# Loads, high parts and low parts of the first phase's weight slices in another order, in a hybrid decoder layer

### Which function is being tuned?

```python
mod = silu(c) @ ada_w + ada_b                    # conditioning: c has 9 rows, ada_w is 2048 x 6144
shift, scale, gate = split(mod, 3)
h = rmsnorm(x, g_pre) * (1 + scale) + shift      # normalized, shifted and scaled input
z = h @ w_in                                     # a_x, a_g, q, k, v, b_g: 2048 x 8192
y_a = pool_mixer(...)  ;  y_b = retention(rotary(q), rotary(k), v)
gates = sigmoid(h @ w_merge + b_merge)           # 2048 x 4096
out = rmsnorm((g_a * (y_a @ w_a_proj) + g_b * (y_b @ w_b_proj)) @ w_out, g_post)
y = x + gate * out
```

### Which lines change?

SyncE's queue in the first phase: each round's four conditioning slots were issued together and then two slices; now two slots, a slice, two slots, a slice. The load of `cnt_t` moves from behind the gates' store to just behind `trig_t`. ScalarE makes the high part of slice 2p before `ada_copy(p)` and not after it. On VectorE, the pieces of slice 2p - 1's low part stand ahead of `take_sum` of slice 2p - 2 and not behind it; all three pieces of slice 2p's low part stand directly behind `normalize(p)`, ahead of `take_sum(2p - 1, 0)`, where they were spread around `low_h(p)`; and slice 0's low part comes ahead of `make_h(0)`. No instruction is added or removed, and TensorE's order is the same.

```diff
-            def load_ada(p):
-                for s in range(4):
+            def load_ada(p, slots):
+                for s in slots:
                     u = 4 * p + s
...
             for p in range(8):
-                load_ada(p)
+                load_ada(p, (0, 1))
                 load_slice(2 * p)
+                load_ada(p, (2, 3))
                 load_slice(2 * p + 1)
             for c in range(3):
                 load(0, c)
             sp.dma_start(trig_t[:, :, :], trig).then_inc(trig_in, 16)
+            sp.dma_start(cnt_t[:, :, :], cnt_in).then_inc(trig_in, 16)
             sp.dma_start(hc[:, :], headc[0]).then_inc(head_in, 16)
             load(0, 3)
             load(0, 4)
             sp.wait_ge(sig_ready, FIRST)
             sp.dma_start(gates_dram, gate_sig[:, :, :]).then_inc(gates_out, 16)
-            sp.dma_start(cnt_t[:, :, :], cnt_in).then_inc(trig_in, 16)
             sp.dma_start(s_t[:, :, :], sret[0]).then_inc(state_in, 16)
...
             for p in range(8):
+                split_slice(2 * p)
                 ada_copy(p)
-                split_slice(2 * p)
                 split_h(p)
                 split_slice(2 * p + 1)
...
             normalize(0)
-            make_h(0)
             for n in range(3):
                 split_slice(0, n)
+            make_h(0)
             low_h(0)
             for p in range(1, 8):
                 for n in range(3):
+                    split_slice(2 * p - 1, n)
                     take_sum(2 * p - 2, n)
-                    split_slice(2 * p - 1, n)
                 normalize(p)
+                for n in range(3):
+                    split_slice(2 * p, n)
                 take_sum(2 * p - 1, 0)
                 make_h(p)
                 take_sum(2 * p - 1, 1)
-                split_slice(2 * p, 0)
                 low_h(p)
-                split_slice(2 * p, 1)
                 take_sum(2 * p - 1, 2)
-                split_slice(2 * p, 2)
             for n in range(3):
+                split_slice(15, n)
                 take_sum(14, n)
-                split_slice(15, n)
```

### What did one profiled run look like?

The page is one execution under the profiler, slowest core; times in us unless marked ns, Lnnn a source line. Parts: engine busy times, 40 slices in busy tenths (PEclk is TensorE's granted clock), DMA queues, the critical chain, the costliest instruction groups (busy, mean ns, idle before and its releaser), DMA issues.

```text
span 969.6 us, 18710 instructions
## 1 busy us (share of the span) xinstructions
PE 922.6 (95%) x7794; PEld 883.4 (91%) x7794; DVE 537.0 (55%) x755; ACT 417.3 (43%) x518; POOL 54.9 (6%) x38
## 2 busy tenths in 40 slices
PE   4798989899999999999999999999999999999997
PEld 1677778899999999999999999999999999999997
DVE  3555553476666766667666555445543544446664
ACT  4213135365465655645545434433533333344330
POOL 0000000001101010110103112000000000000000
PEclk9989999999999999999999999999999999999999
DMA  9998947648586585856865565567767576645535
GB/s 374 409 377 337 379 175 271 212 154 291 184 303 215 185 307 162 320 194 218 288 220 194 192 195 181 174 244 233 290 257 280 201 263 255 258 156 186 185 131 179
DMA packets 43321, 233.48 MB, mean 241 GB/s; under 512 B 9088, under 2 KB 14080, under 8 KB 17792
## 3 DMA queue, kind: packets, MB, share of 16 engines
q1 hardware_dynamic: 43264, 232.64, 66.2%
HBM read 218.78 MB, written 13.84 MB: 240 GB/s over the span
## 4 chain that ended last, share of the span: by engine, by line
PE 85%; DVE 8%; DMA 3%; issue 2%; ACT 1%; SPq 0%; DVEq 0%; ACTq 0%
PE bank L412 23%; PE bank L413 22%; PE bank L414 22%; PE bank L461 3%; PE bank L386 3%; DVE w_lo L992 3%; PE bank L463 2%; PE bank L462 2%; DVE s_t L1132 2%; PE bank L396 2%; DMA ada_ring<-ada 1%; DVE w_lo L1007 1%; DMA raw<-stream 1%; DMA cnt_t<-cnt_in 1%; PE bank L584 1%
## 5 line engine op out<-in xcount | busy, mean ns | idle before, releaser
L412 PE MATMUL bank<-h_hi,w_hi 128*128 128x264 f32 x1344 | 387.0, 288 | 7.7 <-DVE w_lo L992 7.5
L413 PE MATMUL bank<-h_lo,w_hi 128*128 128x264 f32 x1344 | 381.7, 284 | 0.0
L414 PE MATMUL bank<-h_hi,w_lo 128*128 128x264 f32 x1344 | 381.2, 284 | 0.0
L992 DVE TENSOR_TENSOR w_lo<-raw,w_hi 128x2048 fp32r<-128x2048 f32 x123 | 281.5, 2288 | 152.9 <-PE bank L414 146.0
L412 PEld LDWEIGHTS bank<-h_hi,w_hi 128*128 128x128 f32 x1344 | 253.9, 189 | 13.4 <-ACT work L738 6.4
L413 PEld LDWEIGHTS bank<-h_lo,w_hi 128*128 128x128 f32 x1344 | 254.1, 189 | 0.3
L414 PEld LDWEIGHTS bank<-h_hi,w_lo 128*128 128x128 f32 x1344 | 252.8, 188 | 0.0
L674 ACT ACTIVATE w_hi<-raw 128x2048 fp32r<-128x2048 f32 x124 | 237.2, 1913 | 30.7 <-PE bank L414 18.5
L461 PE MATMUL bank<-h_hi,w_hi 128*128 128x264 f32 x192 | 63.1, 329 | 18.8 <-DVE w_lo L1007 13.6
L412 PE MATMUL bank<-yb_hi,w_hi 128*128 128x264 f32 x256 | 73.2, 286 | 0.4 <-DVE w_lo L992 0.4
L412 PE MATMUL bank<-m_hi,w_hi 128*128 128x264 f32 x256 | 72.7, 284 | 0.0
(11 more groups left out here) (180 smaller groups left out, 1142.3 us busy)
## 6 DMA issues: line engine op xcount, KB each, us to landing
raw<-stream SPq DMA_DIRECT2D x124, 1024.0 KB, 4.9
ada_ring<-ada SPq DMA_DIRECT2D x32, 1024.0 KB, 11.6
gate_ring<-ada SPq DMA_DIRECT2D x16, 1024.0 KB, 6.5
raw<-first_w SPq DMA_DIRECT2D x16, 768.0 KB, 9.9
s_t<-sret SPq DMA_DIRECT2D x8, 1024.0 KB, 5.4
v_all<-v_dram SPq DMA_DIRECT2D x8, 1024.0 KB, 6.6
nret_s<-s_t SPq DMA_DIRECT2D x8, 1024.0 KB, 8.2
x_t<-xT SPq DMA_DIRECT2D x1, 2112.0 KB, 7.7
```

The source lines that it names most:

```text
L412: pe.matmul(out, wh[:, cols], hi[:, k, :], start=(k == 0), stop=False)
L413: pe.matmul(out, wh[:, cols], lo[:, k, :], start=False, stop=False)
L414: mm = pe.matmul(out, wl[:, cols], hi[:, k, :], start=False, stop=(k == depth - 1))
L992: dve.tensor_tensor(lo, raw[:, c % 3, :], hi.bitcast(f32), ALU.subtract).then_inc(lo_ready, 1)
```

### How fast was the old version?

| what | value |
|---|---|
| time, median of 3 runs | 969.23 us (969.15 to 970.47) |
| the profiled execution's own time | 971.4 us |
| its span, first to last instruction | 969.6 us |
| TensorE matmuls busy | 922.6 us, 95% of the span |
| VectorE, ScalarE busy | 537.0 us, 417.3 us |
| mean granted TensorE clock | 0.987 of full speed |
| moved by DMA | 233.48 MB, mean 241 GB/s |

### What happened to the run time?

New time over old: 0.9732, so faster.

| | before | changed |
|---|---|---|
| median | 969.61 us (4 runs, 969.15 to 970.47) | 943.67 us (4 runs, 943.0 to 944.58) |
| profiled execution, its span | 971.4, 969.6 us | 943.0, 941.2 us |

The ratio is 0.9732, with a 95% interval of 0.9715 to 0.9749: 25.9 us less. The forecast was 942.7, from a sum of -26.5. The two profiled executions lie further apart, 28.4 us: the one of the kernel before, at 971.4 us, lies above all four of its timed runs, and the one of the changed kernel is the fastest of its four. e8 looks into the first.

What follows compares the result with a forecast made beforehand. TensorE, busy 95% of the span, was taken as the bound, leaving only its idle time and clock. Terms -12.5 - 1.1 - 9.2 - 6.2 + 2.5 gave -26.5 us: 942.7 from 969.23, 8-in-10 range 940.5 to 950.

Steps and rivals of the forecast that it cites:

- The stalls, -12.5 and -1.1: First phase: TensorE's low-part waits go, -12.5 us ahead of even slices in seven rounds, -1.1 ahead of slice 15.
- rival (a): Part of the stalls remains, thin `low_h` margin or DMA lead: 4 to 7 us in all, about 948; chance 0.18.
- ScalarE: High part of even slices, made before `ada_copy`, is ready some 3 us before VectorE's pieces want it.
- The clock, -9.2: Six slow even slices on TensorE return to full clock once the idle goes: 6 times (6.23 - 4.70), -9.2 us.
- rival (b): TensorE's clock falls all the same, from recurring narrow-tile conditioning matmuls: price 9.2 us, 951.9; chance 0.08.
- The table, -6.2: Head 0: earlier `cnt_t` removes the third unit's 4.5 us wait and 1.7 us of low clock, -6.2 us.
- The start, +2.5: TensorE's first slice starts at 31.8 us, not 29.33: slice 0's load ahead +1.87, VectorE's pieces ahead +0.6.
- A round of 13.4 us: First phase: TensorE's round without idle and at full clock, 4.70 + 8.73 us.
- The transfers: First phase: DMA takes 13.7 us a round at 420 GB/s; its lead falls from 6 to 4.5 us and holds.
- Rival (c): DMA bounds the first phase at 360 GB/s, so the gain is only 11.5 us: 957.7; chance 0.04.
- Rival (d): Slower: late slice loads hold `ada_copy` on ScalarE, at a rate below 331 GB/s; 976.6 at 315; chance 0.03.

Runs made afterwards that it cites:

- e8: The kernel before, unchanged, run once more for a second profile: profiled execution 972.33 us, span 970.5.
- e4: Changed kernel with only VectorE's pieces of the even slices put back around `low_h`: 966.61 us, ratio 0.996.
- e5: Changed kernel with the pieces of the odd slices' low parts back behind `take_sum` of the same pair: 944.76 us, ratio 0.9728.
- e6: Changed kernel with ScalarE's high part of the even slices back behind `ada_copy`: 957.28 us, ratio 0.9859.
- e1: Kernel before with only the load of `cnt_t` moved to just behind `trig_t`: 963.91 us, ratio 0.9928.
- e7: Changed kernel with round 0 in the old order on SyncE, ScalarE and VectorE, later rounds as changed: 942.13 us, ratio 0.97.
- e3: Changed kernel with SyncE's old order in the phase, four conditioning slots and then two slices: 942.37 us, ratio 0.9711.
- e9: Changed kernel with the start as before, and slices 3 to 15 loading only their first half: 940.1 us, ratio 0.9686.
- e10: Changed kernel with slices 3 to 15 loading only their first half, 384 KB: 943.83 us, ratio 0.9727.

### Why was the prediction right?

**The stalls, -12.5 and -1.1.** Right. The waits are gone, and e4 and e5 bring back just these two amounts, 12.5 and 1.1 us, each with its own piece of the order. But the margin that rival (a) doubted was not the 0.5 us of the forecast. I had measured it to the end of the odd slice's last matmul (60.24 in the round shown, 0.36 us behind `low_h`), and the next matmul starts 0.16 us before that end. With 0.17 to 0.20 us from `low_h`'s end to TensorE, where a matmul that waits takes 0.15, there was next to nothing to spare. That rival (a) stayed out is partly luck.

**ScalarE.** Right as a condition: e6 shows that VectorE's new order without it gives back 12.3 us.

**The clock, -9.2.** Right in kind: e4 has the low stretches back with the idle, and the changed kernel has none from 36 us to the phase's end, so rival (b) falls. The size is slightly off. The prediction puts the six slow stretches all at 6.18 to 6.25 us; two of them took 6.11 and 6.15, and less 4.70 each the six make 8.9. It is also that of one run: e1 has five slow slices and 7.1 us. What decides whether the clock falls behind such an idle stays open.

**The table, -6.2.** 7.0 alone (e1), 5.9 taken back (e2).

**The start, +2.5.** In the profiled pair 31.98 - 29.33 = 2.65. Against e7, which differs from the changed kernel in the start only, it is 3.65. The step had left out TensorE's clock: between slots 1 and 2 TensorE is idle for 2.76 us now, the clock then stands at 0.50, and the matmuls that sum the squares of x take 1.25 us where e1, e3 and e7 show 0.71. The stretch in the changed kernel and in e7:

```profile
21.00:23.00 2.00, 1.95 (x17) 0.68 (x17) 0.00 (x0) 0.00 (x0) 0.00 (x0) 0.50 1.06 439
```

```profile
21.00:23.00 2.00, 0.93 (x6) 0.52 (x4) 1.14 (x1) 1.65 (x3) 0.00 (x0) 1.00 1.03 426
```

With the old start both occur: the first slice comes at 28.33 and 28.43 (e7, e1) behind 0.71 us, and at 29.33, 29.44 and 29.16 (the first profile, e8, e9) behind 1.25 or 1.23. With the new start all six traces have 1.25. So the new start costs 2.5 to 3.7 us by which of the two the old one takes, and the forecast's 2.5 fits the pair that I had before me. (The clock column of the first profile reads 1.00 there, where e8 reads 0.54 and 0.61 over the same durations; in the first profile it cannot be relied on that early.)

**A round of 13.4 us.** It is 13.22. I had joined two pieces with an idle between them, and so kept what a matmul takes longer behind an idle and the overlap that is lost there, 0.2 us a round. The sum of the terms has no such part either: from round 1's conditioning matmuls to head 0 the kernel before takes 157.30 - 35.85 = 121.45 us and the changed one 135.68 - 38.30 = 97.38, which is 24.1 less where the terms gave 22.8. These 1.3 us made the kernel faster than forecast.

**The transfers.** Rival (c) falls: the queue ran at 418 GB/s in full rounds, and e10 shows that nothing waits for it. By the 360 of the rival or the 358 of the Trainium skill ("DMA: Bandwidth & Descriptors", Bandwidth) a round of 5.77 MB could not have been shorter than 16 us; the trace does not agree with that figure, for one core alone. (The same section of the Trainium skill gives 358 as what a core gets when both cores of a pair stream, and this kernel runs on one core; the prediction left that out.) But the lead that I had put at 4.5 us in round 7 was 1.4: the last slot landed at 118.80 us and not at 117.0, since slots land 13.97 us apart from round to round (21.01 to 118.80) and not 13.7, and TensorE took it at 120.24 and not at 121.5. ScalarE already stood 0.45 us for slice 14's load. e7 starts 3.65 us earlier and runs out of this lead. Rival (d), with its rate of 331 GB/s, never came near.

In all, -20.3 was forecast up to head 0 (157.3 - 20.3 is 137.0; the prediction writes 137.3) and -21.6 came in the profiled pair, -6.2 behind it and -6.8 came; by medians -26.5 and -25.9. Of the 2.5 us between the profiled pair's difference and the medians', 1.8 are the first profile above its median and 0.7 the changed kernel's profile below its own. That is spread from run to run, whose cause stays open. The mechanism is thus the forecast one; that the total comes within 1 us is in part luck, since the sizes of the clock, the start and the rounds are each off by some tenths to 1 us and partly cancel.

### What carries over to other kernels?

When an engine that works in the order of the code idles for another's result, and then does late some work whose input was ready long ago, move that work into the hole. But look one engine back: its input must be made earlier too, or half of the gain is lost (e6). A semaphore that joins two tables binds the reader to the later one; see what stands ahead of it in the queue. And once compute no longer waits, compare bytes per round with time per round: here 13.2 us of matmuls stood on some 14 us of transfers, and of an earlier start of 3.65 us only 1.3 were left at the phase's end (e7).

### What was unexpected of the hardware?

TensorE's granted clock fell to 0.5 (1.2 GHz; 0.52 over the 3.5 us shown in e8) behind idles of 1.76 to 1.93 us in five or six cases of seven, not always the same ones. It did not fall behind idles of 1.1 to 1.3 us (slice 15 in the kernel before, e1, e5 and e8; e6). That the length alone makes the difference is not shown, since those idles lie at other places in a round.

A queue kept full moved 411 to 426 GB/s into one core in each stretch of 4 us from 28 to 116 us. Its landings did not depend on when the engines began: the last slot came at 118.80 us in the changed kernel and 118.87 in e7.

A restart behind an idle cost TensorE about 0.2 us beyond the idle itself: a fast round of the kernel before is 15.20 us, 13.44 without its idle of 1.76, against 13.22 with none.
